# The latent stream kept token-major from the router on, the last expert turn written apart, and the router's weights as the stationary operand

## The chip, the cores and the metric

The kernel runs on one core of one Trainium2 chip. The metric is the device time in microseconds (us) of one execution. TensorE is called PE (its weight loads PEld), VectorE DVE, ScalarE ACT, SyncE SP.

## The reference, cut to what matters

Two layers of a mixing trunk over 256 latent and 256 context tokens of width 1024. The last part of layer 1, which the change touches, runs on the 256 latent tokens alone:

```python
hx = modulate(rmsnorm(x, norm2_g[layer]), sh2, sc2)
x = x + g2 * moe_swiglu(hx, w_router, b_router, w_gate_up, w_down)
return rmsnorm(x, final_norm_g)

def moe_swiglu(h, w_router, b_router, w_gate_up, w_down):
    logits = h @ w_router + b_router
    top_v, top_i = lax.top_k(logits, 2)
    gates = one_hot(top_i) weighted by softmax(top_v)      # (tokens, 8)
    for e in range(8):
        y = y + gates[..., e:e + 1] * swiglu(h, w_gate_up[e], w_down[e])
    return y
```

Each expert has a 1024 x 5632 and a 2816 x 1024 matrix in fp32. The gate g2 and the final norm's weight are vectors over the 1024 channels.

## The kernel before, in words

**Layout.** The stream lies channel-major in `xT`: 8 tiles of 128 channels, each with 512 columns (context tokens 0 to 255, latent tokens 256 to 511). A per-channel factor is then a per-partition scalar.

**Split products.** The large products take each fp32 operand as a high part and a low part, both of type fp32r, and make three matmuls of a product (high by high, high by low, low by high). For weights, SP loads units of 1 MB into `raw` (six slots), ACT copies a unit into `wH` (`high`, L1368), DVE subtracts to get `wL` (`low`, L1889), and PE multiplies (`contract`, L989 and L993; the down projection, L1036 and L1042). A weight unit of the part ahead of the experts goes the same way (L1100, L1437).

**Ahead of the experts.** The output projection of layer 1 gives 8 channel tiles; DVE adds each to the stream (`residual`, L1741), ACT squares it, PE sums the squares over channels with a matrix of ones (L619), ACT and DVE make the normalised tiles, of which ACT writes `hlat` (L1139). PE multiplies `hlat` (stationary, 128 x 128) with the router weights (moving, 8 columns, L923), then transposes `hlat` to token-major (L929). ACT and DVE split that into `hxtokH` (L1335) and `hxtokL` (L1848), while DVE works out the top two and each token's slot in its expert's list (L1828 to L1859); `pick` is the resulting 0/1 matrix. `gather` (L945) multiplies `hxtok` with `pick`: 32 fp32r matmuls for the up to 128 tokens of an expert. ACT and DVE split the result into `hTe`.

**The expert loop.** A loop of hardware branches (`Fori`) takes one turn for each expert, 8 here. A turn: 22 units of gate and up weights, 11 units of down weights; the down result is in banks 4 and 5. DVE and ACT make its scaled high and low part `y` (L1398, L1955). The scatter of turn n (`scatter`, L951, 16 matmuls with `y` stationary and `spread` moving) runs inside turn n + 1, half after weight unit 1 and half after unit 3, and DVE adds it to `xT` times the gate g2 (`accumulate`, L1882). The gather for turn n + 1 runs inside turn n; the last turn also gathers, prefetches two weight units (`ahead`) and loads them, for a turn that does not come.

**The end.** After the loop the last scatter runs (L951), DVE adds (L1963), ACT squares (L1402), PE sums the squares (L1061), ACT takes the root (L1404), DVE the reciprocal over 256 columns and the product (L1970, L1973), PE transposes 16 blocks (L1069), ACT copies them out of PSUM (L1408), and SP stores them in two transfers.

Each engine's order is the order of its code; semaphores are the only link between engines.

## Time and profile before

| | |
|---|---|
| median of 3 runs | 1761.47 us (1758.51 to 1762.0) |
| the profiled execution | 1761.38 us |
| its span, first to last instruction | 1759.6 us |
| mean granted PE clock | 0.974 of full |
| PE busy | 1689.4 us, 96% |
| DVE busy | 1156.5 us, 66% |
| ACT busy | 913.1 us, 52% |
| from HBM | 399.78 MB, 228 GB/s over the span |

PE's clock has two levels, 1.2 and 2.4 GHz; the profile gives it as a share of the full level, 0.50 or 1.00. A matmul of plain fp32 operands shows as two records in the trace, one of fp32r operands and one transpose as one. The time of an execution is its span and 1.8 us around it.

### The profile page before, as it was taken

What the parts mean: (1) busy time and instruction counts of PE and PEld (TensorE: products, weight loads), DVE (VectorE), ACT (ScalarE), POOL (GpSimd) and SP (SyncE); (2) the same over time, 40 slices, a digit from 0 to 9 for tenths busy, and PEclk for the clock granted to TensorE, in tenths of its full rate; (3) what the DMA queues carried; (4) which work ended last, traced back from release to release, by engine and by line L of the source; (5) the groups of instructions that cost most, each with busy time, mean ns of one, the idle gap of its engine ahead of it and who ended that gap; (6) DMA issues with size and microseconds to landing.
All of it is one profiled execution on the core that took longest, in us unless ns stands there. A gap on an engine that the chain in (4) does not pass through costs nothing.

```text
span 1759.6 us, 22285 instructions
## 1 busy us (share of the span) xinstructions
PE 1689.4 (96%) x8509; PEld 1363.5 (77%) x8509; DVE 1156.5 (66%) x1282; ACT 913.1 (52%) x892; POOL 0.2 (0%) x4
## 2 busy tenths in 40 slices
PE   5999999999999998898989999999999999999997
PEld 2788658988888886786687888888888888888885
DVE  3684455622223334864557888897989889798986
ACT  3523532422222222634337676776867777676765
POOL 0000000000000000000000000000000000000000
PEclk8899999999999999898979999999999999999998
DMA  9526483222322232333927989797999989797993
GB/s 353 158 81 215 153 306 112 88 90 91 95 96 96 84 96 72 97 120 123 355 72 245 336 306 390 283 384 289 388 337 336 380 294 387 286 385 294 381 365 111
DMA packets 214017, 401.66 MB, mean 228 GB/s; under 512 B 8096, under 2 KB 80072, under 8 KB 213960
## 3 DMA queue, kind: packets, MB, share of 16 engines
q1 hardware_dynamic: 213520, 400.71, 63.9%
q8 instruction: 41, 0.67, 0.2%
q10 hardware_dynamic: 440, 0.15, 0.0%
q14 instruction: 16, 0.13, 0.0%
HBM read 399.78 MB, written 1.05 MB: 228 GB/s over the span
## 4 chain that ended last, share of the span: by engine, by line
PE 91%; DVE 3%; ACT 2%; DMA 2%; issue 1%; ACTq 0%; DVEq 0%
PE bank L989 19%; PE bank L580 12%; PE bank L581 12%; PE bank L582 12%; PE bank L993 9%; PE bank L1036 9%; PE bank L1042 4%; PE bank L945 2%; PE bank L605 2%; PE bank L734 2%; PE bank L717 1%; PE bank L963 1%; PE bank L951 1%; DMA raw<-in_w_in_dram 1%; DVE wL L1437 1%
## 5 line engine op out<-in xcount | busy, mean ns | idle before, releaser
L1889 DVE TENSOR_TENSOR wL<-raw,wH 128x2048 fp32r<-128x2048 f32 x264 | 598.2, 2288 | 89.6 <-ACT wH L1368 89.6
L1368 ACT ACTIVATE wH<-raw 128x2048 fp32r<-128x2048 f32 x264 | 504.4, 1918 | 153.8 <-PE bank L993 82.8
L989 PE MATMUL bank<-wH,hTeH 128*128 128x512 f32 x704 | 282.2, 401 | 2.7 <-DVE hTeL L1895 2.7
L989 PE MATMUL bank<-wH,hTeL 128*128 128x512 f32 x704 | 278.9, 396 | 0.0
L1437 DVE TENSOR_TENSOR wL<-raw,wH 128x2048 fp32r<-128x2048 f32 (+1 forms) x67 | 151.1, 2257 | 193.2 <-ACT wH L1100 193.2
L580 PE MATMUL bank<-hH,wH 128*128 128x512 f32 (+1 forms) x624 | 234.1, 375 | 15.9 <-DVE wL L1437 8.9
L581 PE MATMUL bank<-hL,wH 128*128 128x512 f32 (+1 forms) x624 | 232.8, 373 | 0.0
L582 PE MATMUL bank<-hH,wL 128*128 128x512 f32 (+1 forms) x624 | 232.6, 373 | 0.0
L1100 ACT ACTIVATE wH<-raw 128x2048 fp32r<-128x2048 f32 (+1 forms) x67 | 126.1, 1882 | 139.8 <-PE bank L582 127.8
L993 PE MATMUL bank<-wL,hTeH 128*128 128x512 f32 x704 | 193.6, 396 | 0.0
L989 PEld LDWEIGHTS bank<-wH,hTeH 128*128 128x128 f32 x704 | 132.7, 188 | 32.8 <-issue 2.9
L993 PEld LDWEIGHTS bank<-wL,hTeH 128*128 128x128 f32 x704 | 132.8, 189 | 32.2
L989 PEld LDWEIGHTS bank<-wH,hTeL 128*128 128x128 f32 x704 | 133.0, 189 | 29.5
L580 PEld LDWEIGHTS bank<-hH,wH 128*128 128x128 f32 x624 | 119.5, 191 | 41.2 <-issue 10.9
L581 PEld LDWEIGHTS bank<-hL,wH 128*128 128x128 f32 x624 | 119.6, 192 | 22.3
L582 PEld LDWEIGHTS bank<-hH,wL 128*128 128x128 f32 x624 | 119.3, 191 | 22.4
L1036 PE MATMUL bank<-wH,actTH 128*128 128x512 f32 x352 | 111.9, 398 | 0.0
L1036 PE MATMUL bank<-wH,actTL 128*128 128x512 f32 x352 | 110.9, 396 | 0.0
L1042 PE MATMUL bank<-wL,actTH 128*128 128x512 f32 x352 | 96.5, 396 | 0.0
L1042 PEld LDWEIGHTS bank<-wL,actTH 128*128 128x128 f32 x352 | 66.1, 188 | 16.0
L1036 PEld LDWEIGHTS bank<-wH,actTL 128*128 128x128 f32 x352 | 66.1, 188 | 15.9
L1036 PEld LDWEIGHTS bank<-wH,actTH 128*128 128x128 f32 x352 | 65.0, 188 | 14.6
(247 smaller groups left out, 2208.7 us busy)
## 6 DMA issues: line engine op xcount, KB each, us to landing
raw<-in_moe_w_gate_up_dram SPq DMA_DIRECT2D x162, 1024.0 KB
raw<-in_moe_w_down_dram SPq DMA_DIRECT2D x88, 1024.0 KB
raw<-in_w_mod_dram SPq DMA_DIRECT2D x48, 1024.0 KB
raw<-in_w_in_dram SPq DMA_DIRECT2D x22, 1024.0 KB
raw<-in_ffn_w_gate_up_dram SPq DMA_DIRECT2D x44, 512.0 KB
raw<-in_moe_w_gate_up_dram SPq DMA_DIRECT2D x32, 512.0 KB
raw<-in_ffn_w_down_dram SPq DMA_DIRECT2D x11, 1024.0 KB
raw<-in_w_out_dram SPq DMA_DIRECT2D x8, 1024.0 KB
```

The lines of the kernel that those rows point to most:

```text
L580: mm(o, stationary[0], moving[0], start=start, stop=False)
L581: mm(o, stationary[0], moving[1], start=False, stop=False)
L582: return mm(o, stationary[1], moving[0], start=False, stop=stop)
L605: last = mm(mod_bank[QUAD * j:QUAD * (j + 1), :], condz[:, 4 * half + j, at:at + QUAD], w[:, j, :], start=g == first and half == 0, stop=g ...
L989: mm(o, hTe[m][:, k, :], w[:, i, :], start=k == 0 and m == 0, stop=False)
L993: last = mm(o, hTe[0][:, k, :], w[:, i, :], start=False, stop=k == KT - 1)
L1036: mm(bank[4 + half][:, :], actT[m][:, i, :], w[:, j, half * NCOL:(half + 1) * NCOL], start=i == 0 and m == 0, stop=False)
L1042: last = mm(bank[4 + half][:, :], actT[0][:, i, :], w[:, j, half * NCOL:(half + 1) * NCOL], start=False, stop=i == NHT - 1)
L1100: act_fn(unit_cols(wH, m % SPL, name), unit_cols(raw, at % RAW, name), ACT.Copy).then_inc(high_ready, 1)
L1368: act_fn(wH[:, half, :], raw[:, n % RAW, :], ACT.Copy).then_inc(high_ready, 1)
L1437: V.tensor_tensor(unit_cols(wL, m % SPL, name), unit_cols(raw, at % RAW, name), f(unit_cols(wH, m % SPL, name)), ALU.subtract).then_inc(un ...
L1889: V.tensor_tensor(wL[:, half, :], raw[:, n % RAW, :], f(wH[:, half, :]), ALU.subtract).then_inc(unit_ready, 1)
```

## The change

1. **Router.** `wr` is now the stationary operand (8 columns) and `hlat` the moving one (256 columns). The logits come out as 8 x 256; DVE copies them (`lg8`), PE transposes them in two small steps, and one DVE add with the bias takes both token blocks.
2. **Stream.** PE transposes the latent stream itself (16 blocks, ahead of the router), ACT copies it token-major into the dead context half of `xT` (`xt_tokens`). The gate g2 is spread to rows by 8 matmuls (`broadcast_rows`) and lies in `gate_row`; the final norm's weight is spread the same way at the end.
3. **Gather.** `hxtok` and `pick` are plain fp32: 16 fp32 matmuls (32 records) and no `hxtokL`. The gather and what follows it go by halves.
4. **Expert output.** DVE multiplies banks 4 and 5 with the slot weight and the gate row (`yp`), ACT copies the high part, DVE subtracts. The scatter has `spread` stationary and `y` moving: 8 matmuls of 512 columns, and `accumulate` is a plain add.
5. **Last turn.** `turn(item, last_turn)` is written twice: in the loop for all turns but the last, and once after it, without gather and without prefetch.
6. **End.** ACT squares a token block with a running sum per token, the root and the reciprocal are over one column, DVE multiplies straight into `outsb`, SP stores. No transposes, no sum of squares on PE.
7. **Order.** The weight unit that was split between residual tiles 6 and 7 is split later (`m in (2, 4)`, then `high_to(SBASE + 2)` and `low_to(SBASE + 2)`); the clearing of `y` and `spread` moves behind the routing. Some semaphores are merged.

```diff
             for k in range(KT):
                 pe.wait_ge(hh_ready[1][1], k + 1)
-                for b in range(LTB):
-                    last = mm(bank[b][:, 0:NE], hlat[:, k, b * P:(b + 1) * P], wr[:, k, :], start=k == 0, stop=k == KT - 1)
+                last = mm(bank[0][0:NE, 0:LAT], wr[:, k, :], hlat[:, k, :], start=k == 0, stop=k == KT - 1)
             last.then_inc(logit_mm, 1)
+            pe.wait_ge(lg_ready, 1)
+            for b in range(LTB):
+                last = tp(bank[1][:, b * NE:(b + 1) * NE], lg8[:, b * P:(b + 1) * P], ident[0:NE, 0:NE])
+            last.then_inc(lg_tp, 1)
...
-                    for b in range(LTB):
-                        for m, part in enumerate(hxtok):
-                            last = mm(bank[6 + k // 4][:, (k % 4) * P:(k % 4 + 1) * P], part[:, b, k * P:(k + 1) * P],
-                                      pick[:, b, :], start=b == 0 and m == 0, stop=b == LTB - 1 and m == 1)
+                    for b in range(LTB):
+                        last = mm(bank[6 + half][:, j * P:(j + 1) * P], hxtok[:, b, k * P:(k + 1) * P], pick[:, b, :],
+                                  start=b == 0, stop=b == LTB - 1)
...
+            def broadcast_rows(b0, col):
+                for m in range(KT):
+                    last = mm(bank[b0 + m // 4][:, (m % 4) * P:(m % 4 + 1) * P], col(m).to_broadcast([P, P]), ident,
+                              start=True, stop=True)
+                return last
...
+                if not last_turn:
+                    low(item, 0, ahead=True)
+                dve.wait_ge(down_mm, item * DN + DN + 1)
+                for half in range(2):
+                    c = slice(half * NCOL, (half + 1) * NCOL)
+                    V.scalar_tensor_tensor(yp[:, c].rearrange("p (k t) -> p k t", k=2), flat_bank(4 + half), gslot[:, 0:1],
+                                           gate_row(half), ALU.mult, ALU.mult).then_inc(yp_ready, 1)
+                if not last_turn:
+                    low(item, 1, ahead=True)
                 for half in range(2):
                     dve.wait_ge(yh_out, 2 * item + half + 1)
                     c = slice(half * NCOL, (half + 1) * NCOL)
-                    last = V.scalar_tensor_tensor(y[1][:, c], bank[4 + half][:, :], gslot[:, 0:1], f(y[0][:, c]),
-                                                  ALU.mult, ALU.subtract)
-                last.then_inc(y_ready, 1)
+                    V.tensor_tensor(y[1][:, c], yp[:, c], f(y[0][:, c]), ALU.subtract).then_inc(y_ready, 1)
```

PE's rows between the last sum of squares of layer 1 and the first gather, before (`lg` is the logits, `rt` the routing tables):

```order
L619 MATMUL bank<-sq,const 128x256 x2
L923 MATMUL bank<-wr,hlat 128x8 x16
L929 MATMUL bank<-const,hlat 128x128 x16
L933 MATMUL bank<-rt,const 128x8
L934 MATMUL bank<-rt,const 128x8
```

and in the changed kernel, up to the read of the number of turns:

```order
L942 MATMUL bank<-const,xT 128x128 x16
L946 MATMUL bank<-hlat,wr 8x256 x8
L950 MATMUL bank<-const,lg_110 128x8 x2
L957 MATMUL bank<-const,hlat 128x128 x16
L961 MATMUL bank<-rt,const 128x8
L962 MATMUL bank<-rt,const 128x8
L963 MATMUL bank<-rt,const 128x8
L964 MATMUL bank<-rt,const 128x8
L965 MATMUL bank<-rt,const 128x8
L973 MATMUL bank<-pick,hxtok 128x128 x16
L990 MATMUL bank<-const,mod 128x128 x8
L1039 TENSOR_LOAD nitems
```

Sixteen transposes stand ahead of the router, two small ones behind it, and eight spreading matmuls behind the gather.

DVE's rows at the end of a turn of the loop, before:

```order
L1889 TENSOR_TENSOR wL<-raw,wH 128x2048
L1888 REGISTER_ALU
L1889 TENSOR_TENSOR wL<-raw,wH 128x2048
L1955 SCALAR_TENSOR_TENSOR yL<-bank,gslot,yH 128x512 x2
L1920 REGISTER_ALU
L1920 COMPARE_AND_BRANCH
```

and in the changed kernel:

```order
L1939 TENSOR_TENSOR wL<-raw,wH 128x2048
L1999 ISA
L2002 SCALAR_TENSOR_TENSOR yp<-bank,gslot,xT 128x512 x2
L1938 REGISTER_ALU
L1939 TENSOR_TENSOR wL<-raw,wH 128x2048
L2009 TENSOR_TENSOR yL<-yp,yH 128x512 x2
L2011 REGISTER_ALU
L2011 COMPARE_AND_BRANCH
```

The two products stand between the two prefetched units, and two subtractions behind them.

PE's last rows, before (16 scatter matmuls, of which the last four stand here):

```order
L951 MATMUL bank<-spread,yH 128x256
L951 MATMUL bank<-spread,yL 128x256
L951 MATMUL bank<-spread,yH 128x256
L951 MATMUL bank<-spread,yL 128x256
L1061 MATMUL bank<-sqf,const 128x256 x8
L1069 MATMUL bank<-const,xT 128x128 x16
```

and in the changed kernel, from the last down projection on:

```order
L1083 MATMUL bank<-wL,actTH 128x512 x4
L1092 REGISTER_ALU
L990 MATMUL bank<-const,vec 128x128 x8
L1094 REGISTER_ALU
L979 MATMUL bank<-yH,spread 128x512
L979 MATMUL bank<-yL,spread 128x512
L1096 REGISTER_ALU
L979 MATMUL bank<-yH,spread 128x512
```

Nothing of PE stands behind the scatter any more; the spreading of the final norm's weight stands ahead of it.

## Rows read from the trace of the kernel before

**Rows 1.** Page, first part: busy us, share of the span, instructions.
```profile
PE 1689.4 (96%) x8509; PEld 1363.5 (77%) x8509; DVE 1156.5 (66%) x1282; ACT 913.1 (52%) x892; POOL 0.2 (0%) x4
```
**Rows 2.** Busy time by stretch, one turn: engines, clock, DMA share, GB/s.
```profile
1129.00:1230.00 101.00, 101.00 (x474) 82.71 (x474) 87.75 (x65) 73.46 (x52) 0.00 (x0) 1.00 0.93 343
```
**Rows 3.** Timeline before the router: start, us, engine, line [idle before, releaser].
```profile
895.97 2.29 DVE L1437 TENSOR_TENSOR wL<-raw,wH 128x2048 fp32r<-128x2048 f32 x1 [2.29 <-ACT wH L1100]
897.13 0.59 PE L619 MATMUL bank<-sq,const 128*128 128x256 f32 x2
898.18 0.48 DVE L1741 SCALAR_TENSOR_TENSOR xT<-bank,mod,xT 128x256 f32<-128x256 f32 x1
```
**Rows 4.** Timeline from the router to the first expert matmul.
```profile
903.37 6.97 PE L923 MATMUL bank<-wr,hlat 128*128 128x8 f32 x32 [3.50 <-ACT hlat L1139]
...
905.90 0.91 ACT L1139 ACTIVATE hlat<-hpre,mod 128x256 f32<-128x256 f32 x2 [0.15 <-DVE hpre L1498]
...
910.58 0.37 DVE L1830 TENSOR_TENSOR rt<-bank,rbias 128x8 f32<-128x8 f32 x2
...
913.77 2.48 DVE L1848 TENSOR_TENSOR hxtokL<-bank,hxtokH 128x512 fp32r<-128x512 f32 x4
...
916.78 0.48 DVE L1859 TENSOR_SCALAR pick<-const,slotpos 128x128 fp32r<-128x128 f32 x2
...
925.63 1.29 DVE L1895 TENSOR_TENSOR hTeL<-bank,hTeH 128x512 fp32r<-128x512 f32 x2 [6.37 <-ACT hTeH L1342]
...
927.15 0.79 PE L989 MATMUL bank<-wH,hTeH 128*128 128x512 f32 x1 [2.67 <-DVE hTeL L1895]
```
**Rows 5.** Busy time by stretch, L945 alone: the first gather and the ninth.
```profile
917.00:927.00 10.00, 7.06 (x32) 6.90 (x32) 0.50 0.00 0
...
1700.00:1706.00 6.00, 3.77 (x32) 3.65 (x32) 1.00 1.03 410
```
**Rows 6.** Busy time by stretch, all engines, around the router.
```profile
900.00:902.00 2.00, 0.00 (x0) 0.00 (x0) 1.59 (x1) 0.38 (x1) 0.00 (x0) 0.78 0.94 341
...
910.00:912.00 2.00, 2.00 (x11) 2.00 (x12) 1.37 (x8) 0.60 (x1) 0.00 (x0) 0.50 0.04 8
...
930.00:932.00 2.00, 2.00 (x7) 1.58 (x6) 1.14 (x1) 0.00 (x0) 0.00 (x0) 0.54 0.00 0
```
**Rows 7.** Timeline: plain fp32 matmuls of 129 and of 256 columns.
```profile
849.08 1.73 PE L734 MATMUL bank<-vtok,prob 128*128 128x129 f32 x14
...
1744.35 3.62 PE L1061 MATMUL bank<-sqf,const 128*128 128x256 f32 x16
```
**Rows 8.** Timeline of PE and DVE at the end of the third turn.
```profile
1232.04 0.40 PE L989 MATMUL bank<-wH,hTeH 128*128 128x512 f32 x1
...
1232.80 2.29 DVE L1889 TENSOR_TENSOR wL<-raw,wH 128x2048 fp32r<-128x2048 f32 x1 [0.43 <-ACT wH L1368]
1235.01 1.40 DVE L1955 SCALAR_TENSOR_TENSOR yL<-bank,gslot,yH 128x512 fp32r<-128x512 f32 x2
...
1237.23 4.48 DVE L1889 TENSOR_TENSOR wL<-raw,wH 128x2048 fp32r<-128x2048 f32 x2
...
1237.64 0.28 PE L951 MATMUL bank<-spread,yH 128*128 128x256 f32 x1
...
1240.44 1.10 PE L993 MATMUL bank<-wL,hTeH 128*128 128x512 f32 x4
```
**Rows 9.** Timeline of the end.
```profile
1735.57 1.10 PE L1042 MATMUL bank<-wL,actTH 128*128 128x512 f32 x4
...
1737.05 2.29 DVE L1889 TENSOR_TENSOR wL<-raw,wH 128x2048 fp32r<-128x2048 f32 x1 [0.36 <-ACT wH L1368]
...
1740.90 0.55 PE L951 MATMUL bank<-spread,yH 128*128 128x256 f32 x1 [4.23 <-DVE yL L1955]
...
1755.92 0.60 ACT L1408 ACTIVATE outsb<-bank 128x512 f32<-128x512 f32 x1 [0.26 <-PE bank L1069]
```
**Rows 10.** Page, fifth part: line, count, busy us, mean ns, idle before.
```profile
L1368 ACT ACTIVATE wH<-raw 128x2048 fp32r<-128x2048 f32 x264 | 504.4, 1918 | 153.8 <-PE bank L993 82.8
```

More of the change, by code:

```diff
@@ L994, in contract, with turn @@
                 last.then_inc(gu_mm, 1)
-            pe.wait_ge(hxtok_ready, 4)
-            pe.wait_ge(hxlow_ready, 4)
             pe.wait_ge(pick_ready, 1)
-            gather()
+            for half in range(2):
+                pe.wait_ge(hxtok_ready, 2 * half + 2)
+                pe.wait_ge(xtok_ready, 4)
+                gather(half)
+            broadcast_rows(4, lambda m: mod[:, 1, 40 + m, 1:2]).then_inc(grow_mm, 1)
             pe.sem_inc(down_mm, 1)
             pe.wait_ge(route_ready, 1)
-            n_items = pe.value_load(nitems[0:1, 0:1], min_val=NE, max_val=2 * NE)
-            with pe.Fori(0, n_items) as item:
-                pe.wait_ge(hte_ready, item + 1)
+            final = pe.value_load(nitems[0:1, 1:2], min_val=NE - 1, max_val=2 * NE - 1)
+            def turn(item, last_turn):
                 for b in range(NB):
@@ L1025, in _ @@
                         scatter(1)
-                pe.wait_ge(pick_ready, item + 2)
-                pe.wait_ge(xacc_ready, 2 * item + 3)
-                gather()
+                if not last_turn:
+                    pe.wait_ge(pick_ready, item + 2)
+                    pe.wait_ge(xacc_ready, 2 * item + 3)
+                    for half in range(2):
+                        gather(half)
                 for n in range(DN):
@@ L1121, in norm_squares, with token_rows @@
                         warm(ACT.Sqrt)
[L1122 removed]
+                    if i == 1 and k in (2, 4):
                         high_to(place["wout", layer, k // 2] + SPL)
+            def token_rows(b, half):
+                sc.wait_ge(xtok_tp, 2 * b + half + 1)
+                act_fn(xt_tokens(b, half), flat_bank(4 + 2 * b + half), ACT.Copy).then_inc(xtok_ready, 1)
             def norm(layer, i):
@@ L1131, in norm @@
                     high_to(2)
+                if layer == 1 and i == 1:
+                    for half in range(2):
+                        token_rows(0, half)
                 for k in range(KT):
@@ L1368, in high, with turn @@
                 act_fn(wH[:, half, :], raw[:, n % RAW, :], ACT.Copy).then_inc(high_ready, 1)
-            sc.wait_ge(gather_mm, 1)
-            gathered()
+            for half in range(2):
+                sc.wait_ge(gather_mm, half + 1)
+                gathered(half)
+            sc.wait_ge(grow_mm, 1)
+            for half in range(2):
+                act_fn(gate_row(half), flat_bank(4 + half), ACT.Copy).then_inc(grow_ready, 1)
             sc.wait_ge(*consumed(SBASE - 1))
             sc.wait_ge(route_ready, 1)
-            n_items = sc.value_load(nitems[0:1, 0:1], min_val=NE, max_val=2 * NE)
-            with sc.Fori(0, n_items) as item:
+            final = sc.value_load(nitems[0:1, 1:2], min_val=NE - 1, max_val=2 * NE - 1)
+            def turn(item, last_turn):
                 for step in range(GU):
@@ L1386, in _ @@
                             transposed(item, b - 1)
-                sc.wait_ge(gather_mm, item + 2)
-                gathered()
+                if not last_turn:
+                    for half in range(2):
+                        sc.wait_ge(gather_mm, 2 * item + half + 3)
+                        gathered(half)
                 for p in range(2 * GU + 2, EXP):
@@ L1866, in _ @@
             link(V.tensor_scalar(nitems[0:1, 0:1], mxc[0:1, :], float(NE), None, ALU.add))
+            link(V.tensor_scalar(nitems[0:1, 1:2], mxc[0:1, :], float(NE - 1), None, ALU.add))
             dve.sem_inc(route_ready, 1)
+            low_to(SBASE + 2)
+            for part in y:
+                last = V.memset(f(part[:, :]), 0.0)
+            last.then_inc(y_ready, 2)
+            V.memset(f(spread[:, :]), 0.0).then_inc(spread_ready, 1)
+            for half in range(2):
+                gathered_low(0, half)
             dve.wait_ge(wexp_ready, 1)
@@ L1875, in _, with accumulate @@
                 link(V.tensor_tensor(gatecol[:, :, r * NE:(r + 1) * NE], gat, tie, ALU.add))
-            def accumulate(r):
-                last = None
-                for j in range(4):
-                    m = 4 * r + j
-                    v = xT[:, m, CTX:TOK]
-                    last = V.scalar_tensor_tensor(v, bank[6 + j // 2][:, (j % 2) * LAT:(j % 2 + 1) * LAT],
-                                                  mod[:, 1, 40 + m, 1:2], v, ALU.mult, ALU.add)
+            def accumulate(b):
+                for half in range(2):
+                    v = xt_tokens(b, half)
+                    last = V.tensor_tensor(v, flat_bank(6 + half), v, ALU.add)
                 last.then_inc(xacc_ready, 1)
@@ L1941, in _ @@
                         hidden(item, b, bank[0][:, 256:512])
-                gathered_low(item + 1)
+                if not last_turn:
+                    for half in range(2):
+                        gathered_low(item + 1, half)
                 for p in range(2 * GU + 2, EXP):
@@ L1949, in _ @@
                         transposed_low(item, WIDE)
-                for p in range(2):
-                    low(item, p, ahead=True)
+                if not last_turn:
+                    low(item, 0, ahead=True)
+                dve.wait_ge(down_mm, item * DN + DN + 1)
+                for half in range(2):
+                    c = slice(half * NCOL, (half + 1) * NCOL)
+                    V.scalar_tensor_tensor(yp[:, c].rearrange("p (k t) -> p k t", k=2), flat_bank(4 + half), gslot[:, 0:1],
+                                           gate_row(half), ALU.mult, ALU.mult).then_inc(yp_ready, 1)
+                if not last_turn:
+                    low(item, 1, ahead=True)
                 for half in range(2):
```

252 lines of the change are left out of this document (130 added, 122 removed).

## The prediction

> **What bounds the kernel now.** The page's busy shares come first: PE is busy 96% of the span, DVE 66%, ACT 52% [rows 1]. A share over the span hides where PE waits, so the second view is the busy time of one expert turn: PE 101.00 of 101.00 us at full clock, DVE 87.75, ACT 73.46, DMA share 0.93 [rows 2]. In the turns PE's own work sets the pace; only what takes a PE instruction out, or makes PE wait, counts there. PE's waits lie at two places, read from the timeline: between the last residual tile and the first expert matmul (898.18 to 927.15) [rows 3, 4], and behind the last down projection, which ends at 1735.57 + 1.10 = 1736.67, up to the end of the span at 1759.6 [rows 9]. At both the order is a chain PE, ACT, DVE, PE with little overlap. The sum is made against the profiled execution's own 1761.38 us, 0.1 us from the median, so no correction is needed.
>
> **The end of the kernel.** Before, it takes 1759.6 - 1736.67 = 22.9 us. First comes a weight unit that nobody uses, on DVE ahead of `yL`; it keeps DVE until 1737.05 + 2.29 = 1739.34, and the scatter starts at 1740.90 [rows 9]. The new chain, counted from PE's end: a first product at +0.1; two products of 0.70 each (a 128x512 pass of that kind, half of the 1.40 us pair) [rows 8], to +1.5. ACT copies the second half in 0.60 (its 128x512 copy) [rows 9], to +2.2; DVE subtracts 512 columns in 0.6 (a quarter of the 2.29 us pass over 2048 columns, plus a start) [rows 8], to +2.9. 0.2 us to PE, as from `hTeL` (925.63 + 1.29) to the first expert matmul [rows 4], then six remaining matmuls of 0.233 us (four in 1.10 us with a drain of 0.40) [rows 9]. DVE adds four pieces of 0.65 us, from about +3.1 to +5.9. ACT squares 1024 columns in 1.0 us, between 0.60 for 512 [rows 9] and 1.92 for 2048 [rows 10], and takes a one-column root in 0.3; both blocks, the second after the first, to +7.6. DVE: reciprocal 0.3, two products 1.4, to +9.4. From the last copy's end (1756.52) to the end of the span it took 3.1 us [rows 9]; the same store gives +12.5. Gain 22.9 - 12.5 = **10.4 us**, bounds 8.5 (0.2 us more at each of nine handovers) and 11.5 (all passes overlapping by 0.1). The eight spreading matmuls (16 records, 2.0 us at the rate below) lie in PE's wait for `y`, which is 2.9 us; without that cover they would cost their 2.0 us.
>
> **The last turn.** It drops the ninth gather, 3.77 us on a PE that never waits there [rows 5]. Gain **3.6 us** (the drain is shared). Its other dropped work (two units on ACT and DVE, two transfers) is on engines that wait.
>
> **Ahead of the router.** The split moved off DVE (895.97 + 2.29 = 898.26) held back the last residual tile at 898.18. PE had issued that tile's products by 897.13, where its sum of squares for tile 6 starts [rows 3]. With a drain of 0.15 and 0.1 us for the handover the tile starts at 897.4: 0.8 us earlier. The unit is split later on DVE, during the gather, where DVE has nothing: it is idle 6.37 us ahead of L1895 [rows 4]. The two memsets of `y` go to the same place. The transfer that waits for that unit's slot is issued about 20 us later; its weights are wanted only in the eighth unit of the first turn.
>
> **Router to first expert matmul.** Here the clock decides. It fell at about 901.1 (mean 0.78 over 900 to 902), after PE had nothing to do from 900 on, and came back at about 931.8, more than 4 us into the 512-column expert matmuls (0.54 over 930 to 932) [rows 6]. All of the stretch ran at 1.2 GHz, the first gather too: 7.06 us against 3.77 us for the ninth [rows 5].
> The router matmuls took 32 records, 903.37 to 910.34 [rows 4]. Now there are 16 records of 256 columns, 0.226 us each at the full level (3.62 us for 16) [rows 7], 0.45 at the low one. They start near 902.5 and can't end before the last `hlat`, which with the 0.8 us is ready at 906.0 (905.90 + 0.91 before) [rows 4]. Bounds for their end: 906.6 (clock up), 909.7 (clock down). No row shows such matmuls at a fallen clock except as bounds; they stream without pause, as the expert matmuls under which it came back, so I take a return on the way and an end at 908.0, 2.3 earlier than before. The logits' way back costs: copy 0.45 (a 256-column pass took 0.48) [rows 3], two small transposes and two handovers 0.95, less one add of 0.2: +1.2. The bias add then starts at 909.2 instead of 910.58. From there to `pick` it was 6.2 us, with 2.48 us of `hxtokL` in it [rows 4]; most of that ran beside the five position matmuls, which stay; I take 0.8 off (bounds 0.4 and, with those matmuls at full clock, 1.4). The gather starts 2.2 us earlier.
> The gather has 32 records as before, now plain fp32: 14 such records of 129 columns took 1.73 us, 0.124 each, against 3.77 / 32 = 0.118 for fp32r [rows 5, 7]; at the low level 0.25. If the clock comes back on the way: 6.0 us for 7.06, 1.0 off. Behind it PE waited 2.67 us for `hTeL` [rows 4]; now half 0 is ready long before, and the 16 spreading records (2.0 us; 4.0 at the low level) stand in the wait: 0.8 off. The expert matmuls from 927.15 to 931.8 ran at half speed [rows 4, 6]; if the clock is up, 2.0 off. Sum: 1.4 + 0.8 + 1.0 + 0.8 + 2.0 = **6.0 us**. Clock up throughout: 2.8 (bias add at 907.8) + 1.4 + 3.1 (gather 4.0) + 0.8 + 2.0 = 10.1 off. Down throughout: the bias add 0.3 late (910.9), `pick` 0.4 off, the gather 0.9 dearer (8.0), the spreading 1.2 longer than the wait it fills, nothing at the experts: 2.0 lost.
>
> A rule to weigh: the Trainium skill, "TensorE: Matmul & The Clock Gate", section PE-mode transpose, says that transposes don't count as PE activity for the clock. This case's trace agrees as far as it goes: the 16 transposes of `hlat` at 910 to 912 ran with PE 2.00 of 2.00 us busy and the clock at 0.50 [rows 6]. By that rule the 16 new transposes ahead of the router don't hold the clock up, and the case "clock up throughout", 10.1 us off, falls away.
>
> **The loop.** Seven turns keep a gather: 32 x (0.124 - 0.118) = 0.2 us each, lower bound 0, upper below. The scatter is 8 x 0.233 = 1.87 us for 16 x 0.118 = 1.88: nothing. DVE's order at a turn's end: unit 0 split, two products (behind PE's end at 1232.04 + 0.2, to 1233.8), unit 1 (2.29, to 1236.0), two subtractions (1.2, to 1237.15); PE wants `y` at 1237.64 [rows 8]: 0.3 us to spare after the handover. DVE then starts unit 2 at 0.75 us after the 1237.23 of before, so it is split at 1240.2; PE wants it at 1240.44 with its weight load 0.2 earlier [rows 8]: a wait of 0.1 us, bounds 0 and 0.4. `accumulate` takes two passes of 512 columns for four of 256 and is not dearer; I book nothing. Per turn 0.3 us, seven turns: **2.1 us lost** (bounds 0 and 4.2).
>
> **Sum.** 1761.4 - 10.4 - 3.6 - 6.0 + 2.1 = 1743.5, rounded to **1743**. The 0.8 us of the residual tile is inside the 6.0.
>
> **Rivals.**
> (a) The clock stays up from the residual on, since PE now has transposes in its longest wait. For it: the wait of 3.50 us shrinks to some 1.6 [rows 4]. Against: transposes left it low at 910 [rows 6]. 1761.4 - 10.4 - 3.6 - 10.1 + 2.1 = 1739.
> (b) The clock stays down to the first turn, as before, and the plain fp32 work costs its double: 1761.4 - 10.4 - 3.6 + 2.0 + 2.1 = 1751. For it: 6.97 us of router matmuls and 7.06 us of gather didn't lift it [rows 4 to 6]. Against: the router matmuls have another shape now, and whether that matters no row tells.
> (c) DVE falls behind at the turn's boundary: `yL` now waits behind unit 1, whose high part waits for a transfer on a queue with a DMA share of 0.93 [rows 2]. With 1 us of stall a turn: 1750. It decides against the change from 18 / 7 = 2.6 us a turn on.
> (d) **Slower**: a plain fp32 gather record of 128 columns costs as one of 256, 0.226 instead of 0.118 [rows 5, 7]. Then each gather costs 32 x 0.108 = 3.5 us more, seven turns 24 us, less the 1.4 us already booked: 1766. For it: `pick` changes with each matmul's block as in no other row. Against: 14 records of 129 columns in 1.73 us. It decides from 2.6 us a gather on.
>
> **How the numbers follow.** My forecast 0.52 (own range 1739 to 1747), (a) 0.15, (b) 0.17, (c) below its point 0.08, (d) or (c) beyond it 0.04, anything else 0.04, half of it with no change. The range reaches from a little below (a) to (b): 1737 to 1752. A change within 0.2% (3.5 us) can't be told from none in a measurement of this kernel. Faster 0.93, within 0.03, slower 0.04.
>
> **What would show it.** The gather's 32 records at 3.6 to 4.0 us in the loop; eight gathers, not nine; turns 101.1 to 101.3 us apart; from the last down matmul to the end of the span 12 to 13.5 us; the first expert matmul near 923, at a clock of 1.00. Wrong it would be if PE shows a wait ahead of the scatter or of unit 2 in each turn, or if the clock's row at 905 to 920 reads 0.50 throughout.

## The result, and the profile after

| | before | changed |
|---|---|---|
| median, same chip | 1761.74 us (4 runs, 1758.51 to 1762.79) | 1735.41 us (4 runs, 1734.01 to 1739.53) |
| ratio, 95% interval | | 0.9858 [0.9846, 0.9870] |
| the profiled execution | 1761.38 us, span 1759.6 | 1734.12 us, span 1732.2 |
| mean granted PE clock | 0.974 | 0.987 |

The change gains 26.3 us; 18.4 were forecast, and 1735.4 lies below the range of 1737 to 1752. A second measurement gave 1738.33 us, inside the range, and the ratio 0.9868 [0.9851, 0.9884], so the time to explain is 1735 to 1738.

The page's first part of the changed kernel answers to [rows 1]:

```profile
PE 1668.1 (96%) x8407; PEld 1339.3 (77%) x8407; DVE 1150.5 (66%) x1250; ACT 906.4 (52%) x885; POOL 0.2 (0%) x4
```

PE has lost 21.3 us of busy time with 102 instructions fewer. At 0.1 to 0.2 us apiece these make 10 to 20 us, and the mean clock has risen from 0.974 to 0.987, so part of it is the clock. Next the busy time by stretch (us and count of PE, PEld, DVE, ACT, POOL; then clock, DMA share, GB/s), which answers to [rows 6] and [rows 2]:

```profile
900.00:902.00 2.00, 1.85 (x8) 0.45 (x8) 1.73 (x4) 1.69 (x5) 0.00 (x0) 1.00 0.00 0
...
910.00:912.00 2.00, 1.49 (x13) 1.49 (x14) 1.75 (x7) 0.13 (x2) 0.00 (x0) 1.00 0.00 0
...
1219.00:1320.00 101.00, 101.00 (x466) 82.38 (x465) 88.53 (x64) 73.83 (x52) 0.00 (x0) 1.00 0.93 343
```

The clock, 0.50 in this stretch before, reads 1.00 from the last residual tile to the expert matmuls. In a turn PE is still busy all the time. The timeline from the last sum of squares (896.00) to the first expert matmul (916.61) answers to [rows 4]:

```profile
896.00 0.70 PE L637 MATMUL bank<-sq,const 128*128 128x256 f32 x2 [0.59 <-ACT sq L1147]
896.54 1.91 PE L942 MATMUL bank<-const,xT 128*128 128x128 f32 x16
...
900.11 4.22 PE L946 MATMUL bank<-hlat,wr 128*8 128x256 f32 x16 [1.66 <-ACT hlat L1175]
...
905.23 0.17 DVE L1873 TENSOR_TENSOR rt<-bank,rbias 128x16 f32<-128x16 f32 x1 [0.37 <-PE bank L950]
...
910.51 3.84 PE L973 MATMUL bank<-pick,hxtok 128*128 128x128 f32 x32 [1.28 <-DVE pick L1904]
...
914.39 0.60 ACT L1380 ACTIVATE hTeH<-bank 128x512 fp32r<-128x512 f32 x1 [1.19 <-PE bank L973]
...
914.75 0.91 DVE L1916 MEMSET yL<- 128x1024 f32 x1 [0.16 <-issue]
...
915.85 1.22 DVE L1898 TENSOR_TENSOR hTeL<-bank,hTeH 128x512 fp32r<-128x512 f32 x2
...
916.61 0.49 PE L1024 MATMUL bank<-wH,hTeH 128*128 128x512 f32 x1 [0.47 <-DVE hTeL L1898]
```

The boundary of two turns answers to [rows 8]. The next turn's first row shows the period, 1320.09 - 1219.26 = 100.83 us (1332.93 - 1232.04 = 100.89 before):

```profile
1219.26 0.40 PE L1024 MATMUL bank<-wH,hTeH 128*128 128x512 f32 x1
1219.46 1.41 DVE L2002 SCALAR_TENSOR_TENSOR yp<-bank,gslot,xT 128x512 f32<-128x512 f32 x2
...
1220.78 2.28 DVE L1939 TENSOR_TENSOR wL<-raw,wH 128x2048 fp32r<-128x2048 f32 x1
...
1222.98 1.28 DVE L2009 TENSOR_TENSOR yL<-yp,yH 128x512 fp32r<-128x512 f32 x2
...
1224.86 0.40 PE L979 MATMUL bank<-yH,spread 128*128 128x512 f32 x1
...
1225.09 4.48 DVE L1939 TENSOR_TENSOR wL<-raw,wH 128x2048 fp32r<-128x2048 f32 x2
...
1320.09 0.40 PE L1024 MATMUL bank<-wH,hTeH 128*128 128x512 f32 x1
```

The subtractions end at 1224.26, 0.6 us before the scatter wants `y`. The scatter has no wait ahead of it, nor has any matmul on unit 2. The gather inside a turn answers to [rows 5] (busy time of L973 alone):

```profile
1183.00:1188.00 5.00, 3.74 (x32) 3.65 (x32) 1.00 1.03 410
```

The end answers to [rows 9]:

```profile
1718.92 1.10 PE L1083 MATMUL bank<-wL,actTH 128*128 128x512 f32 x4
1719.86 1.95 PE L990 MATMUL bank<-const,vec 128*128 128x128 f32 x16
...
1722.34 0.47 PE L979 MATMUL bank<-yH,spread 128*128 128x512 f32 x1 [0.54 <-DVE yL L2009]
...
1724.40 1.06 ACT L1451 ACTIVATE sqf<-xT 128x1024 f32<-128x1024 f32 x1 [0.76 <-DVE xT L2018]
...
1727.69 1.41 DVE L2025 SCALAR_TENSOR_TENSOR outsb<-xT,rsf,bank 128x512 f32<-128x512 f32 x2
```

From the last down projection (1720.02) to the end of the span: 12.2 us, for 22.9.

**Where the 27.4 us between the two spans lie.** "k7" is the start of the last sum of squares of layer 1, 899.16 before and 896.00 after.

| stretch | forecast | changed | second profile |
|---|---|---|---|
| ahead of the change's code | 0 | -2.3 | +1.6 |
| residual tile (tile 6's sum to k7: 2.03, now 1.19) | -0.8 | -0.8 | -0.8 |
| k7 to first expert matmul | -3.2 | -7.4 | -5.5 |
| expert matmuls at half clock | -2.0 | -2.1 | -2.1 |
| turns: period, seven times | +2.1 | -0.4 | -0.4 |
| ninth gather | -3.6 | -3.6 | -3.7 |
| end | -10.4 | -10.8 | -10.8 |
| sum | -17.9 | -27.4 | -21.7 |

The last column is the profile of the second measurement (span 1737.9). What it and the changed kernel share is the change; the rest differs from one execution of the same program to the next. The turns' two lower terms are shares of one number: from the first expert matmul to the last down projection it was 809.52, 803.41 and 803.35 us; the first is from the second group of low-part matmuls (934.03 - 927.15 = 6.88 before, 921.38 - 916.61 = 4.77 after), and the ninth gather is what is left.

### The profile page after: what moved, and what is told of

Read it like the earlier page. It is cut to its first block, busy times and chain, and to the rows that moved or that the text cites. A ratio compares the mean times of both kernels' runs of the same rounds, so it can differ in the third digit from the quotient of the medians.

```text
span 1732.2 us, 22044 instructions
## 1 busy us (share of the span) xinstructions
PE 1668.1 (96%) x8407; PEld 1339.3 (77%) x8407; DVE 1150.5 (66%) x1250; ACT 906.4 (52%) x885; POOL 0.2 (0%) x4
## 4 chain that ended last, share of the span: by engine, by line
PE 92%; DVE 3%; ACT 2%; DMA 1%; issue 1%; ACTq 0%; DVEq 0%
PE bank L1024 19%; PE bank L598 12%; PE bank L599 12%; PE bank L600 12%; PE bank L1077 10%; PE bank L1028 9%; PE bank L1083 5%; PE bank L623 2%; PE bank L752 2%; PE bank L973 1%; PE bank L735 1%; PE bank L998 1%; DMA raw<-in_w_in_dram 1%; PE bank L979 1%; DVE wL L1483 1%
```

## The experiments

Each was timed beside the kernel before on the same chip. "Changed" and "before" name the kernel that an edit starts from.

**The changed kernel again.**

> The changed kernel as it is, to see how its runs scatter and in how many of them the clock falls between the residual and the first expert matmul. Theory H (the clock stays up there because PE's longest wait is now shorter and filled): most runs near 1734 us at a mean clock of 0.987, a few 3 to 6 us longer at 0.983 to 0.985, where the clock fell after all. Rival N (the clock has nothing to do with it, the gain is in the chain alone): the scatter of the times doesn't go with the clock.

1738.33 us, 0.9868 [0.9851, 0.9884]. Its profile has the same order and durations up to the gather, with k7 at 899.89. Then:

```profile
908.00:910.00 2.00, 1.49 (x14) 1.25 (x13) 1.23 (x7) 1.97 (x4) 0.00 (x0) 1.00 0.03 8
...
912.00:914.00 2.00, 1.13 (x10) 1.04 (x10) 0.75 (x5) 2.00 (x3) 0.00 (x0) 0.77 0.00 0
...
918.00:920.00 2.00, 2.00 (x11) 2.00 (x11) 1.84 (x4) 0.60 (x1) 0.00 (x0) 0.52 0.67 164
```

```profile
914.41 6.45 PE L973 MATMUL bank<-pick,hxtok 128*128 128x128 f32 x32 [1.28 <-DVE pick L1904]
```

The clock holds through the router, falls in the short matmuls and waits of the routing, and comes back inside the gather, which takes 6.45 us for 3.84. So the stretch from k7 to the first expert matmul took 20.6 us in one execution and 22.5 in the other. Four experiments below (the last turn in the loop, units ahead of the products, the weight unit as before, the late spreading) leave PE's code in this stretch alone. Of these six profiles in all, three have the clock up throughout and take 20.6 us; in the other three it falls around the start of the gather, and they take 21.5, 22.5 and 22.7 us. A second place lies far ahead of the change: in stretches of 2 us from 66 to 76 this profile reads 0.65, 0.50, 0.50, 0.65, 1.00, and the first one 1.00 throughout.

**The stream's transposes behind the router** (from the changed kernel).

```diff
             last.then_inc(logit_mm, 1)
+            for b in range(LTB):
+                for half in range(2):
+                    for j in range(4):
+                        k = 4 * half + j
+                        last = tp(bank[4 + 2 * b + half][:, j * P:(j + 1) * P], xT[:, k, CTX + b * P:CTX + (b + 1) * P], ident)
+                    last.then_inc(xtok_tp, 1)
...
```

The same lines go out ahead of the router, and ACT's first two copies go behind its `hlat`.

> The changed kernel with the 16 transposes of the stream (and ACT's copies of the first block) moved behind the router matmuls. Work is the same; PE's wait ahead of the router is again some 3.5 us with nothing in it. Order alone costs about 1.5 to 2 us (the transposes now stand ahead of the logits' two small transposes). Theory H1 (the transposes hold the clock up): the clock falls ahead of the router in nearly every run, and the kernel is 6 to 9 us slower than the changed one. Rival R1 (the router's 256-column matmuls keep or bring back the clock, the transposes do nothing, as the skill's page has it): 1.5 to 3 us slower, the clock's row from 902 to 915 at 1.00 or back there by 907.

1740.47 us, 0.9882 [0.9866, 0.9899]. The router starts at the same distance from k7 (904.15 - 899.95 = 4.2 us; 4.1 in the changed kernel), but the clock falls in the wait ahead of it (at 902.8) and is back within the router matmuls (at 909.6):

```profile
902.00:904.00 2.00, 0.00 (x0) 0.00 (x0) 1.83 (x3) 0.50 (x2) 0.00 (x0) 0.70 0.00 0
904.00:906.00 2.00, 1.85 (x5) 0.66 (x6) 1.77 (x4) 1.69 (x5) 0.00 (x0) 0.50 0.00 0
```

The router takes 6.29 us for 4.22, and from k7 to the first expert matmul it takes 24.1 us. This is the clock's course that the forecast took for the changed kernel. Of the two theories each had half: the fall came as H1 has it and the return in the router matmuls as R1 has it, if later than R1's 907, and the cost is R1's, 2.1 us above the changed kernel timed on the same chip, with ranges that overlap.

**The router as before** (changed kernel, its lines L946 and L950 as before).

```diff
-                last = mm(bank[0][0:NE, 0:LAT], wr[:, k, :], hlat[:, k, :], start=k == 0, stop=k == KT - 1)
+                for b in range(LTB):
+                    last = mm(bank[b][:, 0:NE], hlat[:, k, b * P:(b + 1) * P], wr[:, k, :], start=k == 0, stop=k == KT - 1)
...
```

The copy and the two small transposes go, and the bias add is again one for each token block.

> The changed kernel with the router's matmuls as before (hlat stationary, 8 columns moving, 32 records), the logits straight into token-major banks, no copy and no small transposes. The transposes of the stream stay ahead of it. If the clock stays up: the router's 32 records keep up with hlat at 0.11 us each, and the logits' way back (about 1.2 us) is saved: 0.5 to 1.5 us faster than the changed kernel. If the clock hangs on the 256-column router matmuls: it falls between 900 and 912, and the kernel is 5 to 9 us slower.

1739.43 us, 0.9880 [0.9865, 0.9895]. With the transposes kept, the clock still falls, 2 us into the router matmuls, and is back near 908.8, at the end of the transposes of `hlat`:

```profile
900.00:902.00 2.00, 2.00 (x16) 1.90 (x16) 1.71 (x4) 1.69 (x5) 0.00 (x0) 1.00 0.00 0
902.00:904.00 2.00, 2.00 (x10) 1.92 (x10) 0.88 (x2) 1.84 (x6) 0.00 (x0) 0.51 0.00 0
```

It falls again early in the gather (5.46 us). From k7 to the experts: 22.6 us. The 5 to 9 us that I had put on such a fall did not come: the median is 1.1 us above the changed kernel's on the same chip, which the ranges don't resolve. What the clock does is thus read from the traces; the medians don't show that holding it in the router shortens the kernel.

**Transposes alone** (kernel before, with 16 transposes of the stream ahead of the router whose result nobody reads), **the stationary router alone**, and **both**.

```diff
+            for b in range(LTB):
+                for k in range(KT):
+                    tp(bank[4 + 2 * b + k // 4][:, (k % 4) * P:(k % 4 + 1) * P], xT[:, k, CTX + b * P:CTX + (b + 1) * P], ident)
```

> The kernel before with 16 transposes of the stream that nobody reads, ahead of the router, in PE's wait; nothing else changed. Theory H1 (transposes in the wait hold the clock up): the clock stays at 1.00 through the router and the gather; gather 3.8 us for 7.06, expert matmuls at full speed from the first, router at the pace of hlat: 8 to 11 us faster than the kernel before. Rival R1 (transposes don't count): no change within 0.5 us, the clock's row from 904 to 930 at 0.50 as before.

> The kernel before with the router alone changed: wr stationary, hlat moving in 16 records of 256 columns, copy, two small transposes, one bias add. The clock falls in the wait ahead of it as before. Theory R (these matmuls bring the clock back): they start near 903.4 at 0.50, the clock is back by 907 to 910, their end about 1 to 2 us earlier than before, the logits' way back costs 1.2; then the transposes run at full clock, and it may fall again before the gather: 0 to 3 us faster than before. Rival (no return): 16 records at 0.43 to 0.45 us, end at 910.5, then 1.2 us more: about 1 us slower than before.

> The kernel before with the 16 unread transposes in PE's wait and the router's weights stationary, both together; each alone left the clock to fall at 901 or 902. Theory B (it takes both: something in the wait and long streams behind it): the clock stays at 1.00 from the residual through the router, which ends about 0.6 us behind the last hlat, and from the last sum of squares to the first expert matmul it takes 23 to 25 us, for 28.0 before and 27.2 with either alone; it may still fall ahead of the gather. Rival C (chance: where the fall comes depends on the execution, and the four profiles of the changed kernel were lucky): the fall comes at 901 to 903 here too, and the stretch is 26 to 27.5 us.

Transposes alone: 1761.07 us, 1.0001 [0.9992, 1.0010]. Router alone: 1760.5 us, 0.9997 [0.9988, 1.0006]. Both: 1761.31 us, 0.9998 [0.9989, 1.0008]. None of the three shows in the median, yet the clock differs. Alone, the transposes put its fall off from 901.1, 2 us behind k7, to 902.3, 5 us behind it (k7 is at 897.01 there), and then it stays low through gather and first experts:

```profile
902.00:904.00 2.00, 2.00 (x11) 1.91 (x11) 1.65 (x4) 1.69 (x5) 0.00 (x0) 0.57 0.00 0
```

Since one fall a kernel could be chance, here are all six profiles without the full pair of edits: without transposes ahead of the router the clock falls 1.5, 1.7, 2.0 and 2.8 us behind k7, with them and the old router 5.3 and 6.2 us behind it.

The router alone: it falls in the wait, is back at about 907.3, and falls again at 914.2, ahead of the gather at 916.31. Both together hold it until the routing:

```profile
904.00:906.00 2.00, 1.97 (x8) 0.42 (x8) 1.72 (x4) 1.69 (x5) 0.00 (x0) 1.00 0.00 0
...
912.00:914.00 2.00, 1.03 (x10) 0.94 (x9) 1.97 (x4) 0.00 (x1) 0.00 (x0) 1.00 0.00 0
914.00:916.00 2.00, 0.32 (x2) 0.35 (x2) 1.80 (x9) 0.00 (x0) 0.00 (x0) 0.52 0.00 0
```

There `hxtokL` still holds up `pick`, PE is busy for 0.32 of 2 us, the clock falls, and the fp32r gather (915.68 to 922.74) takes 7.06 us at half clock. From k7 to the first expert matmul it took 27.2 us with either edit and 26.6 with both, for 28.0 before: 1.4 us at most, too little for the measurement, and less than the 3 to 5 us that I expected of both.

With the changed kernel this makes a square over the router matmuls: with neither edit the clock is down; with one it falls, by the router alone it is back within them; with both it was up in all eight profiles that have both.

**The gather in plain fp32 alone** (kernel before, without `hxtokL`).

```diff
-        hxtok = [u("hxtokH", 0, [P, LTB, D], f32r), u("hxtokL", KT * LAT, [P, LTB, D], f32r, region=l_at)]
+        hxtok = [u("hxtokH", 0, [P, LTB, D])]
-        pick = u("pick", 6144, [P, LTB, P], f32r)
+        pick = u("pick", 6144, [P, LTB, P])
...
```

> The kernel before with the gather alone changed: hxtok and pick plain fp32, 32 records of 16 matmuls, no hxtokL and no subtraction for it. Theory G (plain fp32 matmuls of 128 columns, two passes each, bring the clock back, which the fp32r gather doesn't): the clock returns inside the first gather, which takes 5 to 6.5 us for 7.06, the first turn's matmuls run at full speed, hxtokL's time is saved: 3 to 5 us faster than before. Rival (the gather's type doesn't matter for the clock, the return needs the 512-column matmuls): the gather takes 7.0 to 7.1 us at 0.50, clock back only some 4 us into the first turn: 0 to 0.8 us faster. In the loop both expect no difference, 3.74 us a gather and turns 100.83 to 100.9 us apart.

1758.3 us, 0.9983 [0.9974, 0.9992]: 3.1 us faster. So it costs nothing in the loop and gains ahead of it:

```profile
916.34 5.44 PE L945 MATMUL bank<-pick,hxtokH 128*128 128x128 f32 x32 [1.37 <-DVE pick L1853]
...
924.45 0.79 PE L989 MATMUL bank<-wH,hTeH 128*128 128x512 f32 x1 [2.67 <-DVE hTeL L1889]
```

```profile
914.00:916.00 2.00, 0.97 (x8) 0.88 (x8) 0.81 (x5) 0.37 (x2) 0.00 (x0) 0.96 0.00 0
...
920.00:922.00 2.00, 1.77 (x12) 1.58 (x10) 0.00 (x0) 0.19 (x1) 0.00 (x0) 0.76 0.00 0
```

In this execution the clock was back once already at 914.1, ahead of the gather and on PE work that this edit leaves alone (the kernel before reads 0.50 there); it fell again 1.2 us into the gather and came back inside it, at 921.0. So part of the short gather, and of the profile's 2.5 us from k7 on, is the difference between executions; the median's 3.1 us rests on eleven runs. The clock came back inside the gather in every profile where it fell around the start of a plain fp32 gather (there are five; the fall lay between 1.3 us ahead of the gather and 1.2 us into it). In none of the four profiles with the fp32r gather ahead of the loop did it.

**The last turn inside the loop** (changed kernel).

```diff
-            with pe.Fori(0, final) as item:
+            with pe.Fori(0, final + 1) as item:
                 turn(item, False)
-            turn(final, True)
...
```

The same is done on ACT and DVE, and SP fetches the two units that nobody uses.

> The changed kernel with the last turn inside the loop again: a ninth gather, and two weight units fetched and split for nobody. My prediction's terms: the gather costs 3.6 us on PE; in the end's chain unit 1 now stands between the products and the subtractions, up to 2.3 us more: 5 to 6.5 us slower than the changed kernel, of which 3.6 inside the last turn and the rest behind it. Rival (the prefetched units are hidden): 3.6 us slower. Rival (jumping out of the loop into code written apart costs something): less than 3.6.

1742.96 us, 0.9896 [0.9882, 0.9910]. The turns take 806.91 us for 803.41, the end 14.89 for 12.18: 6.2 us in the traces, 4.6 and 7.5 against the two medians of the changed kernel.

```profile
1727.67 2.28 DVE L1939 TENSOR_TENSOR wL<-raw,wH 128x2048 fp32r<-128x2048 f32 x1
...
1730.70 0.53 PE L980 MATMUL bank<-yH,spread 128*128 128x512 f32 x1 [2.61 <-DVE yL L2009]
1731.03 0.63 PE L980 MATMUL bank<-yL,spread 128*128 128x512 f32 x1
```

The dead unit stands between the products and the subtractions, PE waits 2.61 us for `yL`, and behind that wait the scatter runs at half clock (matmuls 0.43 us apart instead of 0.23).

**Both prefetched units ahead of the products** (changed kernel), DVE's order of the kernel before.

```diff
                     low(item, 0, ahead=True)
+                    low(item, 1, ahead=True)
                 dve.wait_ge(down_mm, item * DN + DN + 1)
...
-                if not last_turn:
-                    low(item, 1, ahead=True)
```

> The changed kernel with DVE splitting both prefetched units ahead of the two products at a turn's end, as before, in place of between them. It tests how much room DVE has there. By the rows of before, unit 1 is split 0.3 us behind PE's end of the turn's last matmul plus 2.3; then products, copy, subtractions 2.9: y ready 5.5 to 5.8 us after the next turn's first matmul, where PE wants it at 5.6 less its handover of 0.2. Theory of my prediction (DVE is near its limit there): PE waits 0.1 to 0.5 us a turn, turns 100.95 to 101.3 us apart, 1 to 3 us slower in all. Rival (there is room): turns stay at 100.83 and the time is the same.

1750.9 us, 0.9941 [0.9928, 0.9954]: 12.6 and 15.5 us above the two medians of the changed kernel. The turns take 817.91 us, 14.5 more, 2.07 for each of seven. The timeline of one boundary:

```profile
1226.61 2.29 DVE L1939 TENSOR_TENSOR wL<-raw,wH 128x2048 fp32r<-128x2048 f32 x1 [0.40 <-ACT wH L1406]
...
1228.82 1.41 DVE L2003 SCALAR_TENSOR_TENSOR yp<-bank,gslot,xT 128x512 f32<-128x512 f32 x2
...
1229.60 1.29 ACT L1443 ACTIVATE yH<-yp 128x512 fp32r<-128x512 f32 x2 [3.02 <-DVE yp L2003]
...
1230.91 1.28 ACT L1406 ACT_TABLE_LOAD   x1
...
1231.86 0.47 PE L979 MATMUL bank<-yH,spread 128*128 128x512 f32 x1
...
1232.21 3.72 ACT L1406 ACTIVATE wH<-raw 128x2048 fp32r<-128x2048 f32 x2
...
1234.17 0.50 PE L1024 MATMUL bank<-wH,hTeH 128*128 128x512 f32 x1 [1.14 <-ACT wH L1406]
```

The products are late by one unit, so ACT's copies of `y` are, and behind them in ACT's queue stand a table load and the high part of unit 2, for which PE waits 1.14 us. Counted from the turn's first matmul, the scatter starts 0.3 us later than in the changed kernel, unit 2's first matmul on the high part 1.7 and its first on the low part 2.1: that is 0.3 us by a late `yL`, 1.4 more by the high part in ACT's queue, and some 0.4 more by the low part, which DVE makes from the high part. I had asked only whether `y` itself comes in time, and expected far less than the 2.07.

**The weight unit before tile 6 and 7 as before** (changed kernel; the split again between the residual tiles).

```diff
-                    if m in (2, 4):
+                    if m in (2, 4, 6):
...
-                    if i == 1 and k in (2, 4):
+                    if i == 1 and k in (2, 4, 6):
```

> The changed kernel with the weight unit split between residual tiles 6 and 7 again, as before. My prediction: 0.8 us slower, all of it between the sums of squares of tile 6 and tile 7 (2.0 us apart in place of 1.2). The unit is then no longer split behind the routing, which frees DVE 2.3 us ahead of the memsets: if that mattered, the first expert matmul comes up to 0.5 us earlier after the router, and the whole is 0.3 to 0.8 us slower. Rival: the longer wait lets the clock fall more often, 2 to 4 us slower.

1738.22 us, 0.9872 [0.9855, 0.9888]. From tile 6's sum to k7 it takes 2.02 us for 1.19: the edit is worth 0.8 in the trace. The measurement can't tell that from nothing.

**The final norm's spreading behind the scatter** (changed kernel).

```diff
-            broadcast_rows(2, lambda m: vec[:, V_FIN + m:V_FIN + m + 1]).then_inc(grow_fin, 1)
...
                 scatter_part(bank[last_bank(2 + half)][:, :], 1, half).then_inc(scatter_mm, 1)
+            broadcast_rows(2, lambda m: vec[:, V_FIN + m:V_FIN + m + 1]).then_inc(grow_fin, 1)
```

> The changed kernel with the eight spreading matmuls of the final norm's weight behind the last scatter in place of ahead of it, in PE's wait for y. My prediction booked them at nothing, covered by the wait, and at 2.0 us without the cover. Behind the scatter they run beside DVE's adds, ACT's square and root, about 2.7 us, so that they are covered there as well: the end stays at 12.1 to 12.3 us if the clock holds over the wait of 2.6 us, and is 12.5 to 14 us where it falls and the scatter's 8 matmuls take double.

1737.18 us, 0.9860 [0.9843, 0.9877]; in the trace the end takes 14.21 us for 12.18.

```profile
1728.32 0.47 PE L979 MATMUL bank<-yH,spread 128*128 128x512 f32 x1 [2.32 <-DVE yL L2009]
...
1731.15 2.77 PE L990 MATMUL bank<-const,vec 128*128 128x128 f32 x16
...
1733.96 0.16 DVE L2023 RECIPROCAL rsf<-rsf 128x1 f32<-128x1 f32 x1 [1.88 <-PE bank L990]
```

DVE's first reciprocal stands 2.0 us later behind the last down projection (7.97 for 5.96). Two causes share that. The 16 records are behind the scatter instead of in the wait. And with the wait empty the clock falls (0.86 over 1728 to 1730, 0.50 over 1730 to 1732): they take 2.77 us for 1.95, and the scatter ends 5.36 us behind the last down projection for 4.55. So 1.6 of the 2.0 us come from the clock. The median, 1.8 us above one measurement of the changed kernel and 1.2 below the other, doesn't resolve it.

**A version that takes more**: the changed kernel with the gate's spreading ahead of the router, the clearing of `y` and `spread` behind `hTeL`, and four stores instead of two.

```diff
+            broadcast_rows(2, lambda m: mod[:, 1, 40 + m, 1:2]).then_inc(grow_mm, 1)
...
-            broadcast_rows(4, lambda m: mod[:, 1, 40 + m, 1:2]).then_inc(grow_mm, 1)
...
+            for half in range(2):
+                gathered_low(0, half)
             for part in y:
                 last = V.memset(f(part[:, :]), 0.0)
...
-            for half in range(2):
-                gathered_low(0, half)
```

> A version meant to be faster than the changed kernel: the gate's eight spreading matmuls stand in PE's wait ahead of the router, behind the stream's transposes (banks 2 and 3, copied by ACT behind the last hlat), y and spread are cleared behind hTeL, and the output is stored in four transfers. Expected: 1.95 us of spreading and 0.5 us of waiting for hTeL gone ahead of the first expert matmul, so 18.2 to 18.6 us from the last sum of squares to it in place of 20.6 (ACT's two more copies ahead of the router's end are beside PE); the end 0.3 to 0.5 us shorter by the smaller last transfer, if a transfer's time goes with its size; and the clock holds in all runs, since the wait is now full. 2.5 to 3.5 us faster than the changed kernel. Rival: the end of the store is a fixed time, 2.2 to 2.6 us faster; or the copies delay the transposes of hlat by 1 us.

1734.82 us (1732.76 to 1739.28), 0.9860 [0.9837, 0.9882]. That is the lowest median, but not distinguishable from the changed kernel's 1735.41 and 1738.33. In its trace the expert matmuls start 18.25 us behind k7 (20.61 before that edit), and most of it is given back in the first turn:

```profile
914.14 0.49 PE L1028 MATMUL bank<-wH,hTeH 128*128 128x512 f32 x1
...
924.30 0.96 PE L1032 MATMUL bank<-wL,hTeH 128*128 128x512 f32 x3 [1.52 <-DVE wL L1942]
```

The memsets now stand ahead of DVE's next units, PE waits 1.52 us for `wL`, and the turns take 805.20 us for 803.41. The end takes 11.56 us for 12.18. From k7 to the end of the span that makes 1.2 us, for the 2.5 to 3.5 expected; I had not priced the memsets at their new place.

## Why the prediction was wrong, by its own steps

**What bounds the kernel** was read rightly: but for 0.4 us in the turns and the difference between executions, the gain lies at the two places where PE waited, and in the dropped gather.

**The end** (10.4 forecast, 10.8 measured) holds in mechanism and size. The last pair of products starts 7.67 us behind the last down projection (at 1727.69; 8.0 reckoned) and the span ends 4.5 after that. Its condition, that the spreading lies in the wait for `y`, is shown by the version without that cover, which loses 2.0 us in its trace. That the forecast named the same 2.0 is luck: it meant pure work, and 1.6 of it is the clock, which the spreading keeps up.

**The last turn** (3.6): the turns took 3.5 us more with the gather back. The same experiment gives 2.7 us more to the dead unit at the end (2.1 by the later `yL`, the rest behind it, with the scatter at half clock), which the forecast had inside its 10.4.

**The residual tile** (0.8): 0.83 from the two profiles, 0.83 in the experiment that undoes it.

**Router to first expert matmul** is the first step that failed. The forecast took "a return on the way": fall in the wait, return in the router matmuls, an end at 908.0 and the bias add 10.84 us behind the new k7. In all eight profiles with stream transposes and stationary router the clock held through the router; in the changed kernel the router ended 8.33 us behind k7, where the forecast had 9.64, and the bias add came 9.23 us behind it, where case (a) had 9.44. Even with the clock down the forecast's router was too quick: with the fall in the wait its end lay 9.9 us (the router alone) and 10.5 us (transposes behind it) behind k7. From the bias add to the gather it took 5.28 us for 6.83: 1.55 off, where I took 0.8 with a bound of 1.4 (with the gather's edit alone and the clock down for most of the way it was 5.96). The gather took 3.84 or 6.45 us, where I took 6.0. Only behind the gather was it less than forecast (0.4 off, not 0.8): the memsets of `y` and `spread`, which stand behind the late weight unit and which I booked as hidden, ran to 915.93 on DVE and held up `hTeL`, whose last input was there at 914.99. Together 10.3 us in the first profile and 8.4 in the second, against 6.0.

The reason that I gave against case (a) was the rule of the Trainium skill, "TensorE: Matmul & The Clock Gate", section PE-mode transpose. The transposes alone changed no time (1.0001), as the rule would have it. But they did put off the fall (5.3 and 6.2 us behind k7 for 1.5 to 2.8), and moving them behind the router, with the router matmuls at the same distance, let the clock fall in the wait. So here they were not without effect on it, and the row that I read as agreement (low clock at 910 to 912) showed only that transposes didn't lift a clock that had already fallen. What makes it hold needs both edits, which no row before showed and the forecast weighed only one by one. Why the clock falls 2 us into the old router's 32 records of 8 columns, and not in the 16 records of 256 columns, stays open.

**The loop** is the second step that failed: 2.1 us lost forecast, 0.4 gained. The plain fp32 gather is not dearer: seven of them, with all matmuls at 275 ns and 3.7 us for 32 records, against 3.77 for fp32r. The estimate of 0.2 came from 14 records of 129 columns [rows 7], a mean with its start and drain. DVE's steps at the boundary came as reckoned, each about 0.1 us earlier: the subtractions end 5.00 us behind the turn's first matmul (5.1 reckoned, wanted at 5.60), and unit 2's low part half-way through the pair, at 8.07 (8.16 reckoned, wanted at 8.37). The wait of 0.1 us that I booked is not there.

**The rivals.** (a), with a chance of 0.15, is what happened in the router; with the loop at nothing it would have read 1737. Neither (b) nor (c) occurred; behind its first matmul no turn shows a wait of PE. The mechanism of (c), a late `yL`, comes to only 0.3 us a turn even with DVE's old order; that order costs 12.6 us or more mostly by way of ACT's queue, a path that the forecast did not name. (d) is refuted by the gather in the turns (3.74 us) and by the gather alone, which gained 3.1 us.

**What no step could give** is the difference between executions. The profile after is 2.3 us ahead at tile 6's sum of squares, through code that the change doesn't touch. Four of the fourteen profiles, kernels of both kinds, have the clock at 1.00 from 64 to 76 us, and their k7 is at 895.9 to 897.0; the other ten have a fall there and k7 at 898.2 to 900.0. Together with the outcomes before the gather this spans about 6 us, as the runs of one kernel do (1734.01 to 1739.96). Of the 7.6 us by which 1735.4 misses 1743.0, the loop is 2.5, the router 2.4 to 4.3, the end 0.4, and what is left is such differences.

## What to carry to other kernels

Where a chain of short steps stands ahead of long matmuls, read the granted clock for every stretch of the chain, and price the edits together: here two that each let the clock fall held it together. In the router that was 1.6 to 2.2 us in the traces (its end 8.3 us behind k7 for 9.9 and 10.5), and it shows only if no later gap drops the clock again. For a moved DVE step ask not only who waits for its result, but what stands behind the consumer of that result in the next engine's queue. Work put into PE's wait can pay twice, since the wait that it fills is also where the clock falls (at the end 0.4 us by its place and 1.6 by the clock).

## What the runs showed of the hardware

- With a wait of 2.3 to 4.2 us ahead of the last scatter PE's clock fell between 0.8 us ahead of the restart and 1.1 us behind it, in seven of seven profiles (the kernel before and its four variants, the last turn in the loop, the late spreading); with a wait of 0.54 us and 1.95 us of matmuls in front of it, it stayed at 1.00 to the end of the scatter, in seven of seven.
- Where the clock fell between 1.3 us ahead of a plain fp32 gather and 1.2 us into it, it came back inside that gather, in five of five profiles (5.4 to 6.7 us for 32 records). Where it was low at the start of the fp32r gather, it stayed low through all 32 records, in four of four (7.06 us).
- At full clock one plain fp32 matmul of 128 columns costs as much as two fp32r ones: 3.74 us for 16 of the first (32 records), 3.77 us for 32 of the second.
- The same program, on the same data, has its clock fall at a place in one execution and not in the next (66 to 76 us, and the routing).
